# One layer of gated DeltaNet and SwiGLU on eight cores: three orders of work around the triangular solve are changed

### What is the reference?

```python
h = rmsnorm(x, mix_norm_w)
proj = h @ w_in                                   # q, k, v | z | b, a
qkv = silu(causal_depthwise_conv(qkv, conv_w))    # width 4
g = -exp(a_log) * softplus(a + dt_bias); beta = sigmoid(b)
decay = exp(where(incl, gc[i] - gc[j], -inf))     # gc = cumsum(g) in a chunk
L = where(strict, (k_beta @ k.T) * decay, 0)
sol = triangular_solve(L + eye, [v_beta, k_beta * exp(gc)])
for chunk: v_new = u - w @ S; o = q*exp(g) @ S + attn @ v_new
           S = S * exp(g_last) + k_dec.T @ v_new
x = x + (rmsnorm(o) * silu(z)) @ w_out
x = x + (silu(h2 @ w_gate) * (h2 @ w_up)) @ w_down; rmsnorm(x, final_norm_w)
```

### Which lines change?

The change moves work and adds or removes no instruction.

1. `UNIT_HALF` goes from 1 to 3, so DVE adds the ones to `amat` beside record 3 and not between the taps of v beside record 1.
2. `FILL` is [0, 2, 1, 2] for the first two records and then 1 and 1, with windows of 1, 1, 2, 3. So no item stands ahead of record 0, and tiles end ahead of a record (half 3 and half 7) and no longer behind it (mid 3 and mid 7).
3. SP's list is put in another order. In the start the q and z tiles go out as soon as their slots are free. In a group, the decay rows and `store_a` stand ahead of the wait of the group's last weight tile. The four `w_out` tiles, which were issued in one go in group 0, go out one per group behind `load_packed`, in groups 0 to 3.

```diff
-FILL = dict(zip(ORDER, [1, 1] * HALVES + [2, 1, 2, 3, 99]))
+FILL = dict(zip(ORDER, [0, 2, 1, 2] + [1, 1] * (HALVES - 2) + [1, 1, 2, 3, 99]))
...
-UNIT_HALF = 1
+UNIT_HALF = 3
...
             load_kv_tile(3)
+            sp.wait_ge(squares_in_bank, 1)
+            load_wide(2, 2)
             load_kv_tile(4)
 
             sp.wait_ge(gc_rows_made, 1)
             sp.dma_start(decay_rows, gc_rows[:, :]).then_inc(rows_out, 16)
             sp.wait_ge(rows_out, 16)
             load_rows(0)
-            sp.wait_ge(squares_in_bank, 1)
-            load_wide(2, 2)
+            sp.wait_ge(x_squared, KD)
+            sp.wait_ge(h_own_ready, KD)
+            load_wide(3, 3)
             store_a(0)
             load_rows(1)
             load_blocks(0)
-            sp.wait_ge(x_squared, KD)
-            sp.wait_ge(h_own_ready, KD)
-            load_wide(3, 3)
             sp.wait_ge(big_used, 1)
             load_wide(0, 4)
             load_kv_tile(5)
+            sp.wait_ge(big_used, 2)
+            load_wide(1, 5)
             store_solved(0)
             load_packed(0)
-            sp.wait_ge(big_used, 2)
-            load_wide(1, 5)
             load_kv_tile(6)
+            load_rows(2)
+            store_a(1)
+            load_blocks(1)
 
             for g in range(GROUPS - 1):
-                if g + 2 < GROUPS:
-                    load_rows(g + 2)
-                store_a(g + 1)
-                load_blocks(g + 1)
-                if g == 0:
-                    for n in range(NZ):
-                        s = (n + 2) % SLOTS
-                        sp.wait_ge(big_used, n + 3)
-                        sp.dma_start(flat_cols(big[s]), out_tiles[n * P:(n + 1) * P, :]).then_inc(big_in[s], 16)
...
                 for u in range(TILES_GROUP):
                     n = 4 + TILES_GROUP * (g + 1) + u
+                    if u == TILES_GROUP - 1 and g + 2 < GROUPS:
+                        if g + 3 < GROUPS:
+                            load_rows(g + 3)
+                        store_a(g + 2)
                     if n < len(KV_ORDER):
                         load_kv_tile(n)
                     if u == 0:
                         store_solved(g + 1)
                         load_packed(g + 1)
+                    if u == 0 and g < NZ:
+                        s = (g + 2) % SLOTS
+                        sp.wait_ge(big_used, g + 3)
+                        sp.dma_start(flat_cols(big[s]), out_tiles[g * P:(g + 1) * P, :]).then_inc(big_in[s], 16)
+                if g + 2 < GROUPS:
+                    load_blocks(g + 2)
```

More of the change, by code:

```diff
@@ L616, in _ @@
             load_kv_tile(5)
+            sp.wait_ge(big_used, 2)
+            load_wide(1, 5)
             store_solved(0)
             load_packed(0)
-            sp.wait_ge(big_used, 2)
-            load_wide(1, 5)
             load_kv_tile(6)
+            load_rows(2)
+            store_a(1)
+            load_blocks(1)
             for g in range(GROUPS - 1):
-                if g + 2 < GROUPS:
-                    load_rows(g + 2)
-                store_a(g + 1)
-                load_blocks(g + 1)
-                if g == 0:
-                    for n in range(NZ):
-                        s = (n + 2) % SLOTS
-                        sp.wait_ge(big_used, n + 3)
-                        sp.dma_start(flat_cols(big[s]), out_tiles[n * P:(n + 1) * P, :]).then_inc(big_in[s], 16)
-                elif g == 1:
-                    sp.wait_ge(qsum_done, 1)
-                    sp.dma_start(x1[:, :], x_own).then_inc(tail_in, 16)
                 for u in range(TILES_GROUP):
                     n = 4 + TILES_GROUP * (g + 1) + u
+                    if u == TILES_GROUP - 1 and g + 2 < GROUPS:
+                        if g + 3 < GROUPS:
+                            load_rows(g + 3)
+                        store_a(g + 2)
                     if n < len(KV_ORDER):
@@ L643, in _ @@
                         load_packed(g + 1)
+                    if u == 0 and g < NZ:
[4 more added lines that the diff above has]
+                    load_blocks(g + 2)
+                if g == 1:
+                    sp.wait_ge(qsum_done, 1)
+                    sp.dma_start(x1[:, :], x_own).then_inc(tail_in, 16)
             def load_ffn(i):
```

### Where does the old version spend its time?

One profiled execution on the slowest core, in us unless ns is written; L12 is line 12 of the kernel. 1 busy time (PEld: TensorE's weight loads), 2 busy tenths in 40 slices (PEclk: granted clock), 3 DMA queues, 4 the chain that ended last, 5 costly groups with the idle time before them and its releaser, 6 DMA issues.

```text
span 553.8 us, 6910 instructions; the slowest of 8 cores (536.8 to 553.8 us)
## 1 busy us (share of the span) xinstructions
PE 451.1 (81%) x2439; PEld 323.6 (58%) x2439; DVE 302.1 (55%) x680; ACT 242.8 (44%) x604; POOL 140.4 (25%) x141
## 2 busy tenths in 40 slices
PE   3999846986587958895786779587999799999996
PEld 1757524775475846684575658475887466533342
DVE  3957715937666577357856675667676544310000
ACT  5447401683263716361655365435646635112111
POOL 2611403342523154125423322423321001000000
PEclk9999976997797979697989787978999699999999
DMA  7949965973311310130114101410200975999990
GB/s 233 344 131 247 284 220 161 319 301 88 91 40 49 93 27 38 49 114 5 40 49 118 38 11 40 118 38 11 74 8 9 330 298 170 355 307 336 320 409 21
DMA packets 36082, 82.16 MB, mean 148 GB/s; under 512 B 18064, under 2 KB 27216, under 8 KB 32592
## 3 DMA queue, kind: packets, MB, share of 16 engines
q1 hardware_dynamic: 36048, 81.72, 45.6%
HBM read 76.70 MB, written 5.01 MB: 148 GB/s over the span
## 4 chain that ended last, share of the span: by engine, by line
PE 51%; DVE 19%; DMA 17%; issue 3%; ACT 2%; SPq 1%; DVEq 0%
PE bank L754 14%; PE bank L1142 7%; DMA unsolved<-amat 7%; PE bank L1003 4%; DMA solved<-blk_x 3%; PE bank L1163 3%; DVE blk_t L1631 3%; DVE va L1572 3%; PE bank L804 3%; PE bank L907 3%; PE bank L996 3%; DMA big<-in_wide_tiles 3%; DVE pmat L1811 2%; PE bank L1028 2%; DVE amat L1614 2%
## 5 line engine op out<-in xcount | busy, mean ns | idle before, releaser
L754 PE MATMUL bank<-h_hi,wlo 128*128 128x512 f32 x192 | 91.7, 478 | 22.1 <-DVE raw L1526 12.5
L1371 ACT CAST yr<-bank 128x256 fp32r<-128x256 f32 (+1 forms) x128 | 55.0, 481 | 119.9 <-PE bank L1003 119.8
L754 PE MATMUL bank<-h_hi,whi 128*128 128x512 f32 x192 | 81.3, 423 | 0.0
L754 PE MATMUL bank<-h_lo,whi 128*128 128x512 f32 x192 | 81.0, 422 | 0.0
L710 POOL CAST whi<-wraw 128x512 fp32r<-128x512 f32 x47 | 34.6, 736 | 182.7 <-PE bank L754 154.7
L712 POOL TENSOR_TENSOR wlo<-wraw,whi 128x512 fp32r<-128x512 f32 x47 | 66.8, 1422 | 3.8
L754 PEld LDWEIGHTS bank<-h_hi,wlo 128*128 128x128 f32 x192 | 39.9, 208 | 37.3 <-DVE raw L1526 20.5
L1003 PE MATMUL bank<-yr,pmat 128*128 128x256 f32 (+1 forms) x256 | 47.0, 310 | 14.0 <-DVE pmat L1811 14.0
L1003 PEld LDWEIGHTS bank<-yr,pmat 128*128 128x128 f32 x256 | 38.4, 213 | 18.3 <-DVE pmat L1811 17.4
L1572 DVE SCALAR_TENSOR_TENSOR va<-raw,cols,va 128x512 f32<-128x512 f32 x48 | 41.9, 915 | 12.9 <-ACT va L1285 12.9
L754 PEld LDWEIGHTS bank<-h_hi,whi 128*128 128x128 f32 x192 | 39.6, 206 | 9.6
(11 more groups left out here) (222 smaller groups left out, 830.2 us busy)
## 6 DMA issues: line engine op xcount, KB each, us to landing
big<-in_wide_tiles SPq DMA_DIRECT2D x6, 2048.0 KB, 15.1
wraw<-in_kv_tiles SPq DMA_DIRECT2D x23, 512.0 KB, 3.6
late<-in_ffn_tiles SPq DMA_DIRECT2D x5, 2048.0 KB, 14.3
big<-in_out_tiles SPq DMA_DIRECT2D x4, 2048.0 KB, 20.2
big<-in_ffn_tiles SPq DMA_DIRECT2D x4, 2048.0 KB, 9.4
dcmat<-decay_rows SPq DMA_DIRECT2D x8, 512.0 KB, 5.5
unsolved<-amat SPq DMA_DIRECT2D x8, 512.0 KB, 6.4
last<-in_ffn_tiles SPq DMA_DIRECT2D x2, 2048.0 KB, 12.8
```

What stands on the lines that cost most here:

```text
L754: mm = nc.tensor.matmul(bank[stream_bank(st)][:, :], w, r[:, k, :], start=(k == 0 and j == 0), stop=(k == KD - 1 and j == 2))
L1371: op = nc.scalar.copy(yr[:, a, 2 * hf:2 * hf + 2, 0:parts, :], pair[:, :, 0:parts, :])
```

### How fast was the old version?

| what | value |
| --- | --- |
| median of 3 runs | 559.02 us (556.22 to 561.74) |
| the profiled execution, its own time | 555.71 us |
| its span (slowest core, core 4) | 553.8 us; the eight cores 536.8 to 553.8 us |
| PE busy | 451.1 us (81%), x2439 |
| DVE, ACT, POOL busy | 302.1 us (55%), 242.8 us (44%), 140.4 us (25%) |
| granted clock of TensorE, mean of core 4 | 0.904 |
| stretch 0 to 96 us | the start |
| stretch 96 to 136 us | group 0 |
| stretch 136 to 430 us | groups 1 to 6 |
| stretch 430 to 554 us | group 7 and the end; 335 GB/s of DMA from 487 to 530 us |

### Faster or slower?

New time over old: 0.917, so faster.

The changed kernel takes 514.45 us in the median of its runs, against 559.81 us beside it. The ratio is 0.917, with a 95% interval of 0.909 to 0.925. Run again on another chip it gave 513.92 us and 0.919 (0.914 to 0.924). The profiled execution took 513.41 us, with a span of 511.6 us on core 4, the core that was also the slowest before. Ratios are always to the kernel before on the same chip, and they leave out executions in which some of the cores ran for a time at a lower clock.

A forecast was written before the change was run, and what follows sets the result against it. PE's idle and slow clock were taken as what a new order can win. Five groups at -8.0 gave -40, -37 with the `w_out` tiles; start and group 0 gave -13: 506 us profiled, median 509, range 496 to 534.

The forecast's parts named there:

- The k1 wait, -6.2 per group: Groups 1 to 5: PE's idle of 6.2 us on the scan's first state goes, as DVE copies that state sooner.
- The addition's new wait, +2.1: Groups 1 to 5: the moved addition delays DVE, so PE waits 1.5 to 2.6 us ahead of hop k2.
- Tile ends, -1.7: Per group: DVE copies finished tiles while PE does a record, so PE's waits on the copy go; between 0 and -2.2.
- The clock, -2.2: Per group: without the 6 us wait PE's clock stays at 2.4 GHz; 0 if the k2 wait lets it fall again.
- The `w_out` tile behind `packed`, +1 in each of three groups: Groups 1 to 3: a 2 MB tile issued behind `packed` delays its landing, making `fmat` late; between 0 and 3 us.
- The start and group 0, -13: Sooner z tile saves 8 us in the start; group 0 saves 5, mostly its `fmat` wait; between -5 and -19.
- the start's term: Start: the last z tile is issued sooner, `packed` is late next, and 8 us are saved, between 3 and 12.
- Group 6, cost at nothing: Group 6 has no 6 us wait to lose, and later loads only follow PE's progress: 0 us.
- Rival 1: Groups 1 to 5: the clock falls again at hop k2, 17 us more, 526 us; chance 17%.
- rival 2: Nothing issued behind `packed` holds its landing, as descriptors go in ring order: 500 us; chance 8%.
- rival 3: `packed` costs a full `fmat` wait plus slow clock in each of four groups, 16 us more, 525 us; chance 8%.
- rivals 4 and 5: Slower, as waits at records 4 and 7 keep the clock low: 574 us, 4%; k1 stays late: 546 us, 3%.

The follow-up runs named there:

- e4: The kernel before with UNIT_HALF 3 alone (the addition's place): 538.34 us, ratio 0.964.
- e3: The kernel before with SP's new order alone (UNIT_HALF 1, old FILL table): 538.32 us, ratio 0.961.
- e2: The changed kernel with the old table FILL put back: 516.69 us, ratio 0.926.
- e7: The changed kernel, with SP waiting until group 7's `packed` has landed before it issues the first SwiGLU tiles: 509.39 us, ratio 0.911.
- e9: The changed kernel with the start's list of SP put back, the groups as changed: 513.77 us, ratio 0.918.
- e8: The changed kernel with DVE's q taps ahead of `spread_solved(0)` and not behind it: 512.62 us, ratio 0.911.
- e1: The changed kernel with UNIT_HALF put back to 1 (the addition at record 1): 528.33 us, ratio 0.947.
- e5: The changed kernel with UNIT_HALF 5 (the addition at record 5): ratio 0.892.

### Why the prediction came out as it did

The forecast was 509 us with a range of 496 to 534, and the time 514.5. The mechanism in the groups was right. The step that failed is the start with group 0, and group 6 was cost at nothing where it lost; the groups 1 to 5 gave more than the sum had. That the total missed by only 5.5 us is in part luck: the start gave 9 us too little and group 6 lost 5.6, and the groups 1 to 5, with 7 us more than the sum, made up for half of it.

- **The k1 wait, -6.2 per group: held.** No wait for L1758 is left. The place alone removes it (e4), and SP's order alone cuts it from 30.4 to 17.5 us (e3). SP's part was mis-sized: the waits fell by 2.6 us a group, not 1.6. I had counted the issue alone, but the trip fell by about 1 us too. The write no longer has a 512 KB weight tile ahead of it in the queue, which may be why; no run has that alone.
- **The addition's new wait, +2.1: held.** There is 1.4 to 2.4 us ahead of k2 in groups 1 to 5, and up to 1.3 more at record 3. In no group does the addition wait for a DMA. The sum priced `solve`'s first part at 0.9 us, which is right only because POOL is done by then (e4: 3.3 us).
- **Tile ends, -1.7: held in kind.** The waits on `raw` are gone but for one of 2.5 us in the start. Beside the other edits the table is worth about 1 us a group (e2).
- **The clock, -2.2: held, and was undersized.** The mean granted clock rose to 0.89 to 0.96, and PE's busy time fell by 3.5 us a group on core 4. The three terms of idle add up to -5.8 in the sum and measured -5.3, so what the groups gave beyond the sum is the clock and the tile behind `packed`. The five groups together gave 43.7 us against the 37 of the sum. The slow stretch behind record 7, which I had left as it was, became shorter or went in all five groups. A slow stretch behind k2 came in three groups of five.
- **The `w_out` tile behind `packed`, +1 in each of three groups: mis-sized.** On core 4 `packed` took 7 us twice in four, and PE lost 0.6 us in all, in group 0. My price came from one row of one core: in the same execution of the kernel before, `packed` of the start landed in 2.2 to 2.3 us on four other cores, with the same tile 0.4 us behind it. The Trainium skill (DMA: Bandwidth & Descriptors, Queues, rings and completion order) has the descriptors taken in ring order on each engine; at the end of group 6 the longest landing was 9.1 us with tiles close behind and 3.8 with SP's wait between (e7), so what is behind can still delay the landing. The section also says that a DMA's semaphore lands only after every earlier write of that DMA engine; no run here shows whether this is the way of it.
- **The start and group 0, -13: wrong, it gave 3.8.** The z tile came sooner (record 0 by 11.1 us), though at 80.9 us and not by 75, since two 2 MB tiles took 20.6 us to land. "Late next is `packed`" was right too. What failed is the term behind it: the q taps at the duration they had alone. They took 10.13 us and not 4.78, as POOL now worked beside them. `packed` itself came 1.5 us later, with its write behind those two tiles. So record 2 gained 1.5 us where the start's term had 8. Group 0 then gave 2.3 us and not 5: the wait for `fmat` went as forecast, and the addition's new wait ahead of record 4 was not in the sum for this group. e9 and e8 show both sides: the old start gives the same time with short q taps, and q taps taken out of POOL's way give 6.7 us at the solved blocks of group 1. I had used two prices for the addition, beside an idle and a busy POOL, and not for the q taps.
- **Group 6, cost at nothing: wrong, it lost 5.6.** I cost the loads of the end at nothing, as they follow PE. They follow it closely: 0.43 us behind `packed`, 9.1 us to land, 7.0 us of PE's idle. The row of 8.4 us in the earlier trace rows had been used for the `w_out` tiles only. e7 confirms it. Four of the eight cores lost only 0.9 us there, and why is open.

Rival 1 (the clock falls again at k2) came in three groups and did not cost what it was priced at, rival 2 (nothing behind `packed` holds it) fell by e7, and rival 3's full price was paid once, in the group where I had not looked for it. Of rivals 4 and 5 there is no sign.

### What carries over to other kernels?

When a wait for memory stands in an in-order engine's program, look at what is queued behind it: moving the waiting instruction behind the work that others wait for gave 22 us here, SP's new order with the sooner transfer gave 22 as well, and both with the item table 46. Every transfer or engine that a change lets run sooner is to be priced for what it then runs beside: the same 24 instructions took 4.8 or 10.1 us, and the same 64 KB landed in 2.3 or 9.1. A short DMA on the critical path should have landed before megabytes are issued behind it, if there is time for these.

### What did the runs show of the hardware?

- 24 DVE operations of 128x64 (f32, two inputs out of SBUF) take 4.78 us beside an idle POOL and 10.13 us beside POOL's masks and casts. Most of them kept their 0.27 us, and single ones took up to 1.39 us, about as long as one of POOL's operations (1.4 us). Seen so in the traces of the changed kernel, e1, e2, e3 and e5. In e4 five small DVE operations took 3.3 us beside POOL and 1.0 us without it.
- A 64 KB read-back in small pieces lands in 2.2 us on some cores and later on others of the same execution, with the same DMAs around it. With three 2 MB tiles issued 0.43 us behind, it landed in 2.2 to 2.4 us on four cores and in 6.2 to 9.1 us on four. With nothing issued until it had landed (e7), it took 2.3 us on four cores and 3.6 to 3.8 on four.
- With less idle of PE the clock is slow for less time: in groups 1 to 5 on core 4 the idle fell from 56.9 to 30.6 us and the time at 1.2 GHz from 75 to 27 us.
